# The last layer norm's output: the third row block summed by TensorE, copied and stored by ScalarE

## Chip, cores and metric

One core of a Trainium2 chip. The metric is device time in microseconds (us) of one execution of the program; lower is better. Engines: TensorE (PE for its matmuls, PEld for its weight loads), VectorE (DVE), ScalarE (ACT), GpSimd (POOL), SyncE (SP, which here only issues DMAs).

## The reference

One inference step of a decoder layer for two request groups, 256 prompt tokens and 8 x 4 sample tokens, D_MODEL 2048: layer norm, a token mixer (gated short convolution and gated linear attention), layer norm, a squared-ReLU MLP, and a last layer norm. Only the end matters here:

```python
h = layer_norm(ALPHA * h + mix, ln1_w[l], ln1_b[l])
f = jnp.square(jax.nn.relu(h @ w1[l])) @ w2[l]
h = layer_norm(ALPHA * h + f, ln2_w[l], ln2_b[l])
```

with `layer_norm(x, w, b) = (x - mean) * rsqrt(var + EPS) * w + b` over the 2048 features of a row. Outputs are y_prompt (256 rows) and y_sample (32 rows), and four state arrays that are stored long before the end.

## The kernel before, in words

All weights are streamed once through four SBUF slots and multiplied on TensorE in an fp32r high and low part (three matmuls per product, lines 369 to 371). Features lie on the partitions, and the 288 output rows (N) are the moving columns. The program is written out by hand: each engine has its own instruction list, and semaphores (`wait_ge`) order them.

The last layer norm needs rows on the partitions. The 288 rows are three blocks of TT = 96 (NTT = 3): blocks 0 and 1 are prompt rows, block 2 is 64 prompt rows and the 32 sample rows. Features come in four pieces of GW = 512. After each quarter of the last weight product, VectorE adds the residual into `stage` (line 1609), and `row_transposes` (line 401 is its matmul) turns the quarter into PSUM banks gbank 0 to 2, one for each row block. VectorE takes statistics from them (`row_stats_of`, line 1430) and writes `yrow = bank * ln_w` (`scale_rows`, line 1440). So at the end yrow holds x * w, not yet divided by the deviation.

The output is y = rstd * (x * w) + (rstd * -mean) * w + b. The last two terms are a product with few rows: nb_parts holds -mean * rstd in two fp32r parts and ones, five columns for each row block; ln_parts holds five rows made of w and b. What happens after the last row transposes, in order:

- VectorE: three statistics, `aggregate()` (mean and variance, lines 1505 and 1507).
- GpSimd: `inverse_deviation`, rstd = var ** -0.5 (line 1857), which raises `row_scale`.
- VectorE: nbias and nb_parts (lines 1638 to 1642), then `scale_rows(NB - 1)`, three pieces.
- TensorE: waits for nb_parts, transposes it into gbank 3 (line 401), ScalarE copies it to nb_cols (line 1127), and TensorE multiplies nb_cols and ln_parts, a "shift" matmul of 96 x 512 for each piece (line 806).
- VectorE: for each of the twelve pieces one `scalar_tensor_tensor`, y = yrow * rstd + shift bank (line 1649), which raises `yb_ready`.
- SyncE: for each piece a store (line 473); for block 2 a second one with the sample rows (line 475).

The twelve pieces go feature quarter by feature quarter, three row blocks in each:

```python
PIECES = [(t, slice(q * GW, (q + 1) * GW)) for q in range(D // GW) for t in range(NTT)]
shift_bank = [*bank, *gbank[0:3]]
```

There are seven shift banks, so from the eighth piece on TensorE waits for an earlier piece's sum. At the kernel's start TensorE multiplies a 128 x 128 tile of fp32 ones, `keep_clock(48)`, later `keep_clock(6)` (line 489) and twice four of the same (line 543).

Of the kernel before, what the change touches and what calls it, by code (L numbers as in the profile page):

```python
# [27 lines left out]
ACT = mybir.ActivationFunctionType  # L28
AX_X = mybir.AxisListType.X

P = 128
D = 2048
KT = D // P
META, SEQ = 16, 256
# [12 lines left out]
GW = 512  # L47
NB = GW // P
# [9 lines left out]
TT = 96  # L58
NTT = N // TT
# [22 lines left out]
WA_LO = 32  # L82
WA_W = WA_LO + RANK
S0_SLOTS = 3
WARM_FIRST, WARM_NEXT, WARM_BETWEEN = 48, 6, 4
PIECE_SEQS = {5: [0, 1, 2], 6: [3, 4, 5], 7: [6, 7]}
READ_AFTER = [SLOTS - 1, SLOTS, SLOTS + 2]
UPDATE_AFTER = [SLOTS + 3, UNITS, UNITS + 2]
# [3 lines left out]
def build(nc, x_prompt, x_sample, state_conv, state_gla, meta, ln_in_w, ln_in_b, w_in, conv_w,  # L92
# [3 lines left out]
    with ExitStack() as ctx:  # L96
# [5 lines left out]
        def sem(name):  # L102
            return ctx.enter_context(nc.semaphore(name))
# [8 lines left out]
        ident = sb("ident", [P, P])  # L112
        ones = sb("ones", [P, P])
# [5 lines left out]
        rstd = sb("rstd", [P, NTT])  # L119
# [161 lines left out]
        shift_full = sem("shift_full")  # L281
        lnrow_landed = sem("lnrow_landed")
        yb_ready = sem("yb_ready")
        out_stored = sem("out_stored")

        waits_alone = sem("waits_alone")
# [39 lines left out]

        PIECES = [(t, slice(q * GW, (q + 1) * GW)) for q in range(D // GW) for t in range(NTT)]
        shift_bank = [*bank, *gbank[0:3]]


        def split_hi(act, g, i, with_k=None):
# [85 lines left out]
        @block.sync  # L417
        def _(sp):

            sp.dma_start(xrow[0:META, 2, :], x_prompt[0, 2 * P - META:SEQ, :]).then_inc(x_landed[2], 16)  # L420
            sp.dma_start(xrow[META:META + DEC, 2, :], x_sample.rearrange("a b d -> (a b) d")).then_inc(x_landed[2], 16)
            sp.dma_start(xrow[0:META, 0, :], meta).then_inc(x_landed[0], 16)
            sp.dma_start(xrow[META:P, 0, 0:D // 2], x_prompt[0, 0:P - META, 0:D // 2]).then_inc(x_landed[0], 16)
            sp.dma_start(xrow[META:P, 0, D // 2:D], x_prompt[0, 0:P - META, D // 2:D]).then_inc(x_half_landed[0], 16)
            sp.dma_start(xrow[:, 1, 0:D // 2], x_prompt[0, P - META:2 * P - META, 0:D // 2]).then_inc(x_landed[1], 16)
            sp.dma_start(xrow[:, 1, D // 2:D], x_prompt[0, P - META:2 * P - META, D // 2:D]).then_inc(x_half_landed[1], 16)

            for src, at, rows in [(ln_in_w, P_INW, 16), (ln_in_b, P_INB, 16), (ln1_w[0], P_LW, 16), (ln1_b[0], P_LB, 16),
                                  (b_a2[0], P_BA, 8), (gn_w[0], P_GN, 4)]:
                sp.dma_start(prow[at:at + rows, :], src.rearrange("(r c) -> r c", c=P)).then_inc(prow_landed, 16)  # L430
            sp.dma_start(prow[P_CW:P_ALL, :], conv_w[0].rearrange("w (r c) -> (w r) c", c=P)).then_inc(prow_landed, 16)
            def load_unit(u, slot, src):
                sp.wait_ge(lo_ready, u + 1)
                alone(sp)
                sp.dma_start(raw[:, slot, :, :], src.rearrange("(k p) c -> p k c", p=P))\
                    .then_inc(raw_landed[slot], 16)

            def load_group(g, w, row0, col, before_third=None):
                for i in range(UNITS):
                    if i == 2 and before_third is not None:  # L440
                        before_third()
                    load_unit(UNITS * g + i, i % SLOTS, w[bass.ds(row0 + i * UK * P, UK * P), bass.ds(col, GW)])

            def load_wa1():
                sp.dma_start(wa1[:, :, :], w_in[:, WA:WA + P].rearrange("(k p) c -> p k c", p=P))\
                    .then_inc(wa1_landed, 16)

            for h in range(HEADS):
                for j, first in enumerate([CC, None, WV, CX, CB, WGA, WG, WGB]):
                    if first is not None:  # L450
                        load_group(HG * h + j, w_in, 0, first + h * GW, load_wa1 if h == 0 and j == 0 else None)
                        continue
                    for i in range(UNITS):
                        s, rows = i % SLOTS, slice(i * UK * P, (i + 1) * UK * P)
                        sp.wait_ge(lo_ready, UNITS * (HG * h + j) + i + 1)
                        sp.dma_start(raw[:, s, :, 0:DK], w_in[rows, bass.ds(WQ + h * DK, DK)]
                                     .rearrange("(k p) c -> p k c", p=P)).then_inc(raw_landed[s], 16)
                        sp.dma_start(raw[:, s, :, DK:GW], w_in[rows, bass.ds(WK + h * DK, DK)]
                                     .rearrange("(k p) c -> p k c", p=P)).then_inc(k_landed[s], 16)
            for j in range(0, NB):  # L460
                load_group(WO_G + j, w_o, 0, j * GW)
            for b in range(0, FB):
                for j in range(0, NB):
                    load_group(w1_group(b, j), w1, 0, b * D + j * GW)
                for j in range(0, NB):
                    load_group(w2_group(b, j), w2, b * D, j * GW)


            for m, (t, c) in enumerate(PIECES):
                sp.wait_ge(yb_ready, m + 1)  # L470
                a, e = t * TT, (t + 1) * TT
                n_prompt = min(e, SEQ) - a
                sp.dma_start(y_prompt[0, a:a + n_prompt, c], yrow[0:n_prompt, t, c]).then_inc(out_stored, 16)
                if n_prompt < TT:
                    sp.dma_start(y_sample.rearrange("a b d -> (a b) d")[:, c],
                                 yrow[n_prompt:TT, t, c]).then_inc(out_stored, 16)
            sp.wait_ge(out_stored, 16 * (D // GW) * (NTT + 1))
            for s in range(S0_SLOTS):
                sp.wait_ge(s0_stored[s], 1 + 16 * HEADS * len(range(s, NSEQ, S0_SLOTS)))
            sp.wait_ge(S_stored, 1 + 16 * HEADS)  # L480
            sp.wait_ge(tail_stored, 1 + 32 * HEADS)
# [3 lines left out]
        def _(pe):  # L485
# [303 lines left out]
                            between=lambda: row_transposes(pe, None, w2_group(LAST_B, j - 1), row_bank_free(j - 2)))  # L789
            row_transposes(pe, None, END_G, row_bank_free(NB - 2))  # L790

            pe.wait_ge(nb_parts_ready, 1)
            for t in range(NTT):
                last = transpose(gbank[3][0:5, t * TT:(t + 1) * TT], nb_parts[0:TT, t, :].bitcast(F32), TT)
# [3 lines left out]
            for m, (t, c) in enumerate(PIECES):  # L798
                k = m % len(shift_bank)
                if k == m and k < NB:  # L800
                    pe.wait_ge(bank_free[k], bank_frees(END_G))
                elif k == m:
                    pe.wait_ge(row_scaled, NTT * (NB - 1) + k - NB + 1)
                else:
                    pe.wait_ge(yb_ready, m - len(shift_bank) + 1)
                nc.tensor.matmul(shift_bank[k][0:TT, :], nb_cols[:, t * TT:(t + 1) * TT], ln_parts[:, c],
                                 start=True, stop=True).then_inc(shift_full, 1)


        @block.scalar  # L810
        def _(act):
# [311 lines left out]
                    split_hi(act, g + 1, i)  # L1123
            for i in range(SLOTS, UNITS):
                split_hi(act, END_G, i)
            act.wait_ge(nb_cols_full, 1)
            nc.scalar.activation(nb_cols[:, :], gbank[3][0:5, 0:N], ACT.Copy).then_inc(nb_cols_ready, 1)


        @block.vector  # L1130
        def _(dve):
# [301 lines left out]
                    else:  # L1433
                        stat.then_inc(rows_seen, 1)

            def scale_rows(m):

                c = bass.ds(m * GW, GW)
                for t in range(NTT):
                    nc.vector.tensor_tensor(yrow[0:TT, t, c], gbank[t][0:TT, :], ln_w_row[0:TT, c], ALU.mult)\  # L1440
                        .then_inc(row_scaled, 1)

# [60 lines left out]
            def aggregate():  # L1503
                for t in range(NTT):
                    last = nc.vector.bn_aggr(mv[0:TT, t, :], stats[0:TT, t, :, :].rearrange("p q s -> p (q s)"))
                chain(last)
                nc.vector.tensor_scalar(var[0:TT, :], mv[0:TT, :, 1], EPS, None, ALU.add).then_inc(row_stats, 1)
# [121 lines left out]
            for i in range(SLOTS, UNITS):  # L1629
# [4 lines left out]
            row_stats_of(NB - 1, lambda t: full2[t] + NB, False)  # L1634
            dve.wait_ge(rows_seen, NTT * NB)
            aggregate()
            dve.wait_ge(row_scale, 4)
            chain(nc.vector.scalar_tensor_tensor(out=nbias[0:TT, :], in0=mv[0:TT, :, 0], scalar=-1.0, in1=rstd[0:TT, :],
                                                 op0=ALU.mult, op1=ALU.mult))
# [1 line left out]
            chain(nc.vector.tensor_copy(nb_parts[0:TT, :, 0], nbias[0:TT, :]))  # L1641
            nc.vector.tensor_tensor(nb_parts[0:TT, :, 1], nbias[0:TT, :], nb_parts[0:TT, :, 0].bitcast(F32),
                                    ALU.subtract).then_inc(nb_parts_ready, 1)
            scale_rows(NB - 1)
            dve.wait_ge(row_scaled, NTT * NB)
            for m, (t, c) in enumerate(PIECES):
                y = yrow[0:TT, t, c]
                dve.wait_ge(shift_full, m + 1)
                nc.vector.scalar_tensor_tensor(out=y, in0=y, scalar=rstd[0:TT, t:t + 1],  # L1649
                                               in1=shift_bank[m % len(shift_bank)][0:TT, :],  # L1650
                                               op0=ALU.mult, op1=ALU.add).then_inc(yb_ready, 1)
# [280 lines left out]
```

## Time and profile before

| | us |
|---|---|
| median of 3 runs | 1914.62 (1914.61 to 1915.1) |
| the profiled execution, its own time | 1914.64 |
| its span in the profile | 1912.9 |
| TensorE busy | 1898.1 (99%) |
| VectorE busy | 1042.1 (54%) |
| ScalarE busy | 797.8 (42%) |
| mean granted TensorE clock | 0.997 |

The span is the time from the first to the last instruction in the trace; the execution's own time includes what lies around it. A matmul's record ends when its result is out, so records of matmuls in a row overlap: what counts is the distance of their starts. One fp32 matmul can be more than one record. The timeline merges neighbouring instructions of a line: its second column is the time from the first start to the last end.

### The profile page before, as it was taken

The numbers are of one execution on the slowest core, as the hardware profiler recorded it, in microseconds if no ns is written. First come the engines' busy times: TensorE is split into PE (matmuls) and PEld (weight loads), VectorE is DVE, ScalarE is ACT, GpSimd is POOL, SyncE is SP. The second block draws the span as 40 slices with busy tenths as digits, with TensorE's granted clock in tenths as the row PEclk, the third lists the DMA queues.
The fourth block names the chain that finished last, engine by engine and source line by source line (L and its number), as shares of the span: only waits on it lengthen the run. The fifth ranks groups of instructions, "written<-read, shape, count | busy, mean of one in ns | idle before, by whom it ended". The sixth has DMA issues, their size and how long they took to land.

```text
span 1912.9 us, 35544 instructions
## 1 busy us (share of the span) xinstructions
PE 1898.1 (99%) x15224; PEld 1852.5 (97%) x15224; DVE 1042.1 (54%) x1209; ACT 797.8 (42%) x1058; POOL 313.0 (16%) x403
## 2 busy tenths in 40 slices
PE   9999999999999999999999999999999999999997
PEld 8999999999999999999999999999999999999996
DVE  6556555564555644565466775444544454445555
ACT  5543445434454345543353453333333333333331
POOL 3230203212032120321100121001100010001400
PEclk9999999999999999999999999999999999999998
DMA  6655765457655576546654555555555555555542
GB/s 200 187 155 144 241 217 159 147 151 246 210 158 151 159 239 210 154 145 186 211 183 155 163 168 166 166 166 165 168 168 166 168 166 168 166 164 167 166 157 80
DMA packets 176340, 330.32 MB, mean 173 GB/s; under 512 B 11124, under 2 KB 29920, under 8 KB 176008
## 3 DMA queue, kind: packets, MB, share of 16 engines
q1 hardware_dynamic: 161016, 291.21, 50.2%
q10 hardware_dynamic: 9968, 19.16, 2.9%
q0 software_dynamic: 5200, 17.69, 2.8%
q8 instruction: 120, 1.97, 0.4%
q14 instruction: 36, 0.29, 0.0%
HBM read 306.59 MB, written 21.38 MB: 171 GB/s over the span
## 4 chain that ended last, share of the span: by engine, by line
PE 93%; issue 5%; DVE 1%; POOL 1%; ACT 0%; POOLq 0%; DVEq 0%
PE bank L369 28%; PE bank L371 28%; PE bank L370 28%; PE gbank L401 2%; PE gbank L581 2%; PE gbank L594 1%; PE gbank L489 1%; DVE yrow L1649 0%; PE gbank L565 0%; POOL x_hi L1902 0%; PE gbank L734 0%; PE gbank L574 0%; PE gbank L655 0%; PE gbank L553 0%; POOL x_hi L1898 0%
## 5 line engine op out<-in xcount | busy, mean ns | idle before, releaser
L349 DVE TENSOR_TENSOR w_lo<-raw,w_hi 128x1024 fp32r<-128x1024 f32 x544 | 707.4, 1303 | 804.8 <-ACT w_hi L344 804.6
L344 ACT ACTIVATE w_hi<-raw 128x1024 fp32r<-128x1024 f32 x544 | 574.1, 1058 | 919.0 <-PE bank L371 915.2
L369 PE MATMUL bank<-x_hi,w_hi 128*128 128x288 f32 (+2 forms) x3072 | 914.6, 298 | 0.6 <-DVE w_lo L349 0.6
L370 PE MATMUL bank<-x_lo,w_hi 128*128 128x288 f32 (+2 forms) x3072 | 909.7, 296 | 0.0
L371 PE MATMUL bank<-x_hi,w_lo 128*128 128x288 f32 (+2 forms) x3072 | 907.4, 295 | 0.0
L369 PEld LDWEIGHTS bank<-x_hi,w_hi 128*128 128x128 f32 x3072 | 577.2, 188 | 11.0 <-issue 8.2
L370 PEld LDWEIGHTS bank<-x_lo,w_hi 128*128 128x128 f32 x3072 | 577.4, 188 | 3.2 <-issue 1.9
L371 PEld LDWEIGHTS bank<-x_hi,w_lo 128*128 128x128 f32 x3072 | 576.6, 188 | 0.0
L369 PE MATMUL bank<-f_hi,w_hi 128*128 128x288 f32 x1280 | 378.9, 296 | 0.6 <-issue 0.6
L371 PE MATMUL bank<-f_hi,w_lo 128*128 128x288 f32 x1280 | 379.4, 296 | 0.0
L370 PE MATMUL bank<-f_lo,w_hi 128*128 128x288 f32 x1280 | 373.4, 292 | 0.0
L370 PEld LDWEIGHTS bank<-f_lo,w_hi 128*128 128x128 f32 x1280 | 243.9, 191 | 0.0
L369 PEld LDWEIGHTS bank<-f_hi,w_hi 128*128 128x128 f32 x1280 | 240.5, 188 | 0.7 <-issue 0.7
L371 PEld LDWEIGHTS bank<-f_hi,w_lo 128*128 128x128 f32 x1280 | 239.9, 187 | 0.0
L1879 POOL CAST f_hi<-pair 128x1152 fp32r<-128x1152 f32 x16 | 18.3, 1146 | 614.5 <-DVE pair L1582 608.3
L1743 POOL TENSOR_SCALAR kms<-kstk,segmask 96x256 fp32r<-96x256 f32 x32 | 29.5, 923 | 238.6 <-PE gbank L581 154.6
L1881 POOL TENSOR_TENSOR f_lo<-pair,f_hi 128x1152 fp32r<-128x1152 f32 x16 | 56.9, 3555 | 1.3
L1778 POOL TENSOR_TENSOR lev<-lev,QK 128x152 f32<-128x152 f32 (+1 forms) x56 | 37.4, 668 | 67.1 <-ACT lev L922 50.9
L1779 POOL TENSOR_TENSOR lev<-lev,QK 128x152 f32<-128x152 f32 (+1 forms) x56 | 47.4, 847 | 0.0
L1239 DVE SCALAR_TENSOR_TENSOR S<-S,ebl,gbank 128x512 f32<-128x512 f32 x64 | 44.8, 741 | 0.0
L1735 POOL DMA_DIRECT2D S<-in_state_gla x32 | 24.2, 759 | 45.7 <-DVE a1T L1185 31.9
L1098 ACT ACTIVATE pair<-bank 128x288 f32<-128x288 f32 x60 | 24.4, 407 | 14.0 <-PE bank L371 14.0
(259 smaller groups left out, 949.3 us busy)
## 6 DMA issues: line engine op xcount, KB each, us to landing
raw<-in_w SPq DMA_DIRECT2D x256, 512.0 KB, 3.7
raw<-in_w_in SPq DMA_DIRECT2D x224, 512.0 KB, 3.7
out<-S ACTq DMA_DIRECT2D x36, 512.0 KB, 4.9
raw<-in_w_in SPq DMA_DIRECT2D x64, 256.0 KB, 3.1
S<-in_state_gla POOLq DMA_DIRECT2D x32, 512.0 KB, 6.6
raw<-in_w_o SPq DMA_DIRECT2D x32, 512.0 KB, 3.8
out<-yrow SPq DMA_DIRECT2D x8, 192.0 KB, 2.5
xrow<-in_x_prompt SPq DMA_DIRECT2D x2, 512.0 KB, 7.8
```

The lines of the kernel that those rows point to most:

```text
L344: nc.scalar.activation(w_hi[:, s, :, :], raw[:, s, :, :], ACT.Copy).then_inc(hi_ready, 1)
L349: nc.vector.tensor_tensor(w_lo[:, s, :, :], raw[:, s, :, :], w_hi[:, s, :, :].bitcast(F32), ALU.subtract).then_inc(lo_ready, 1)
L369: nc.tensor.matmul(out, wh, a_hi[:, kt, c0:c1], start=(kt == 0), stop=False)
L370: nc.tensor.matmul(out, wh, a_lo[:, kt, c0:c1], start=False, stop=False)
L371: last = nc.tensor.matmul(out, wl, a_hi[:, kt, c0:c1], start=False, stop=(kt == KT - 1))
L401: return nc.tensor.transpose(out, in_, ident[0:rows, 0:rows])
L581: nc.tensor.matmul(gbank[1 + d][:, :], keys[:, d, :], vals, start=True, stop=True)\
L1239: nc.vector.scalar_tensor_tensor(out=S0[:, s, d, :], in0=S0[:, s, d, :], scalar=ebl[:, d, 3 + i:4 + i], in1=gbank[1 + d][:, :], op0=ALU.mu ...
L1743: nc.gpsimd.tensor_scalar(kms[:, i % 2, :, :], kstk[:, :, :], segmask[0:96, i:i + 1], None, ALU.mult)\
L1778: nc.gpsimd.tensor_tensor(x[:, :, 0:L], x[:, :, 0:L], k[:, :, 0:L], ALU.mult)
L1779: last = nc.gpsimd.tensor_tensor(x[:, :, L:2 * L], x[:, :, L:2 * L], q[:, :, L:2 * L], ALU.mult)
L1881: nc.gpsimd.tensor_tensor(f_lo[:, f, :], pair[:, 1, :, :], f_hi[:, f, :].bitcast(F32), ALU.subtract)\
```

## The change

Block 2 (the third row block, `ACT_T`) of each feature quarter is no longer summed by VectorE. TensorE adds rstd * yrow into the shift bank itself, with a second matmul whose weights are a 96 x 96 diagonal of the inverse deviations and whose 512 moving columns are yrow (both fp32). ScalarE makes the diagonal from the identity once GpSimd's power is there, copies each finished bank to yrow (raising the new `ya_ready`) and issues the prompt store of that piece itself; SyncE keeps the sample store and the stores of blocks 0 and 1. VectorE scales block 2 of the last quarter before it waits for GpSimd, the other two after nb_parts. And TensorE multiplies the tile of ones 34 times between the last row transposes and the wait for nb_parts. The diff without the semaphores' allocation:

```diff
-WARM_FIRST, WARM_NEXT, WARM_BETWEEN = 48, 6, 4
+WARM_FIRST, WARM_NEXT, WARM_BETWEEN, WARM_TAIL = 48, 6, 4, 34
...
         shift_bank = [*bank, *gbank[0:3]]
+        ACT_T = NTT - 1
+        LAST_SCALED = [ACT_T, *range(ACT_T)]
+
+        def y_finished(m):
+
+            t = PIECES[m][0]
+            same = sum((u == ACT_T) == (t == ACT_T) for u, _ in PIECES[:m + 1])
+            return (ya_ready if t == ACT_T else yb_ready), same
...
             for m, (t, c) in enumerate(PIECES):
-                sp.wait_ge(yb_ready, m + 1)
+                sp.wait_ge(*y_finished(m))
                 a, e = t * TT, (t + 1) * TT
                 n_prompt = min(e, SEQ) - a
-                sp.dma_start(y_prompt[0, a:a + n_prompt, c], yrow[0:n_prompt, t, c]).then_inc(out_stored, 16)
+                if t != ACT_T:
+                    sp.dma_start(y_prompt[0, a:a + n_prompt, c], yrow[0:n_prompt, t, c]).then_inc(out_stored, 16)
                 if n_prompt < TT:
                     sp.dma_start(y_sample.rearrange("a b d -> (a b) d")[:, c],
                                  yrow[n_prompt:TT, t, c]).then_inc(out_stored, 16)
...
             row_transposes(pe, None, END_G, row_bank_free(NB - 2))
 
+            for _ in range(WARM_TAIL):
+                nc.tensor.matmul(gbank[3][:, 0:P], ones[:, :], ones[:, :], start=True, stop=True)
             pe.wait_ge(nb_parts_ready, 1)
...
-                    pe.wait_ge(row_scaled, NTT * (NB - 1) + k - NB + 1)
+                    pe.wait_ge(row_scaled, NTT * (NB - 1) + LAST_SCALED.index(k - NB) + 1)
                 else:
-                    pe.wait_ge(yb_ready, m - len(shift_bank) + 1)
-                nc.tensor.matmul(shift_bank[k][0:TT, :], nb_cols[:, t * TT:(t + 1) * TT], ln_parts[:, c],
-                                 start=True, stop=True).then_inc(shift_full, 1)
+                    pe.wait_ge(*y_finished(m - len(shift_bank)))
+                last = nc.tensor.matmul(shift_bank[k][0:TT, :], nb_cols[:, t * TT:(t + 1) * TT], ln_parts[:, c],
+                                        start=True, stop=(t != ACT_T))
+                if t == ACT_T:
+                    pe.wait_ge(rstd_diag_ready, 1)
+                    pe.wait_ge(row_scaled, NTT * (c.start // GW + 1))
+                    last = nc.tensor.matmul(shift_bank[k][0:TT, :], diag[0:TT, 0, 0, :], yrow[0:TT, t, c],
+                                            start=False, stop=True)
+                last.then_inc(shift_full, 1)
...
+            act.wait_ge(row_scale, 4)
+            nc.scalar.activation(diag[0:TT, 0, 0, :], ident[0:TT, 0:TT], ACT.Copy, scale=rstd[0:TT, ACT_T:NTT])\
+                .then_inc(rstd_diag_ready, 1)
             act.wait_ge(nb_cols_full, 1)
             nc.scalar.activation(nb_cols[:, :], gbank[3][0:5, 0:N], ACT.Copy).then_inc(nb_cols_ready, 1)
+            for m, (t, c) in enumerate(PIECES):
+                if t != ACT_T:
+                    continue
+                act.wait_ge(shift_full, m + 1)
+                nc.scalar.activation(yrow[0:TT, t, c], shift_bank[m % len(shift_bank)][0:TT, :], ACT.Copy)\
+                    .then_inc(ya_ready, 1)
+                act.wait_ge(*y_finished(m))
+                act.dma_start(y_prompt[0, t * TT:SEQ, c], yrow[0:SEQ - t * TT, t, c]).then_inc(out_stored, 16)
...
-            def scale_rows(m):
+            def scale_rows(m, blocks=range(NTT)):
...
-                for t in range(NTT):
+                for t in blocks:
...
             aggregate()
+            scale_rows(NB - 1, LAST_SCALED[:1])
             dve.wait_ge(row_scale, 4)
...
-            scale_rows(NB - 1)
+            scale_rows(NB - 1, LAST_SCALED[1:])
             dve.wait_ge(row_scaled, NTT * NB)
             for m, (t, c) in enumerate(PIECES):
+                if t == ACT_T:
+                    continue
```

TensorE's list after the last row transposes, before the change (L401 transposes, L806 is the shift matmul; shapes are those of the output):

```order
L401 MATMUL gbank<-ident,stage 96x128 x2
L401 MATMUL gbank<-ident,nb_parts 5x96 [waits nb_parts_ready]
L401 MATMUL gbank<-ident,nb_parts 5x96 x2
L806 MATMUL bank<-x_lo,nb_cols 96x512 [waits bank_free0,ln_parts_landed,nb_cols_ready]
L806 MATMUL bank<-x_lo,nb_cols 96x512 [waits bank_free1]
L806 MATMUL bank<-x_lo,nb_cols 96x512 [waits bank_free2]
L806 MATMUL bank<-x_lo,nb_cols 96x512 [waits bank_free3]
L806 MATMUL gbank<-x_lo,nb_cols 96x512 [waits row_scaled] x3
L806 MATMUL bank<-x_lo,nb_cols 96x512 [waits yb_ready] x4
```

And now (line numbers of the changed kernel; L819 is the shift matmul, L824 the one with the diagonal; ln_parts goes by the name of its buffer, x_lo):

```order
L411 MATMUL gbank<-ident,stage 96x128 x2
L804 MATMUL gbank<-ones 128x128 x34
L411 MATMUL gbank<-ident,nb_parts 5x96 [waits nb_parts_ready]
L411 MATMUL gbank<-ident,nb_parts 5x96 x2
L819 MATMUL bank<-x_lo,nb_cols 96x512 [waits bank_free0,ln_parts_landed,nb_cols_ready]
L819 MATMUL bank<-x_lo,nb_cols 96x512 [waits bank_free1]
L819 MATMUL bank<-x_lo,nb_cols 96x512 [waits bank_free2]
L824 MATMUL bank<-yrow,diag 96x512 [waits row_scaled,rstd_diag_ready]
L819 MATMUL bank<-x_lo,nb_cols 96x512 [waits bank_free3]
L819 MATMUL gbank<-x_lo,nb_cols 96x512 [waits row_scaled] x2
L824 MATMUL gbank<-yrow,diag 96x512 [waits row_scaled,rstd_diag_ready]
```

The 34 matmuls of ones stand ahead of the wait for nb_parts, and every third shift matmul is followed by a matmul with the diagonal.

SyncE's list at the same place, now (before, each group had a third L473 store and no wait ahead of the sample store):

```order
L484 DMA out<-yrow 96x512 [waits yb_ready] x2
L486 DMA out<-yrow 32x512 [waits ya_ready]
L484 DMA out<-yrow 96x512 [waits yb_ready] x2
L486 DMA out<-yrow 32x512 [waits ya_ready]
L484 DMA out<-yrow 96x512 [waits yb_ready] x2
```

The store of the sample rows now waits for ScalarE's copy, and the next quarter's stores stand behind it.

## Rows read from the trace of the kernel before

**Rows 1.** The page: the span, and TensorE's line of section 1.

```profile
span 1912.9 us, 35544 instructions
PE 1898.1 (99%) x15224; PEld 1852.5 (97%) x15224; DVE 1042.1 (54%) x1209; ACT 797.8 (42%) x1058; POOL 313.0 (16%) x403
```

**Rows 2.** Timeline of the end: start us, us, engine, line, operation, count.

```profile
1893.75 1.47 PE L401 MATMUL gbank<-ident,stage 128*96 128x128 f32 x12
...
1897.76 0.88 POOL L1857 TENSOR_TENSOR rstd<-var,minus_half 96x3 f32<-96x3 f32 x1 [86.55 <-DVE var L1507]
...
1899.21 1.88 DVE L1440 TENSOR_TENSOR yrow<-gbank,ln_w_row 96x512 f32<-96x512 f32 x3
...
1899.35 0.41 PE L401 MATMUL gbank<-ident,nb_parts 96*5 96x96 f32 x3 [4.12 <-DVE nb_parts L1642]
...
1900.25 2.02 PE L806 MATMUL bank<-x_lo,nb_cols 5*96 5x512 f32 x4 [0.49 <-ACT nb_cols L1127]
...
1901.12 2.72 DVE L1649 SCALAR_TENSOR_TENSOR yrow<-yrow,rstd,bank 96x512 f32<-96x512 f32 x4
...
1908.37 0.74 DVE L1649 SCALAR_TENSOR_TENSOR yrow<-yrow,rstd,gbank 96x512 f32<-96x512 f32 x1
```

**Rows 3.** The same timeline, SyncE's store issues: the first, one later group, the last.

```profile
1901.89 1.86 SPq L473 DMA_DIRECT2D out<-yrow  x3
...
1906.52 1.42 SPq L473 DMA_DIRECT2D out<-yrow  x3
...
1910.07 0.60 SPq L475 DMA_DIRECT2D out<-yrow  x1
```

**Rows 4.** Windows (last columns: clock, DMA share, GB/s); SyncE's queue: packets, MB, share.

```profile
1902.50:1903.00 0.50, 0.50 0.52 139
...
1906.00:1906.50 0.50, 0.50 0.99 328
...
1907.50:1908.00 0.50, 0.50 1.02 320
...
1911.50:1912.00 0.50, 0.50 0.41 135
...
q1 hardware_dynamic: 1408, 2.36, 59.2%
...
10.00:11.00 1.00, 1.00 (x12) 1.00 (x11) 0.95 (x3) 1.00 (x2) 0.00 (x0) 1.00 1.03 389
```

**Rows 5.** Timeline of TensorE near the kernel's start: multiplications of ones and what follows.

```profile
15.78 1.60 PE L489 MATMUL gbank<-ones 128*128 128x128 f32 x12
17.22 1.69 PE L401 MATMUL gbank<-ident,xrow 128*128 128x128 f32 x9
18.84 1.16 PE L543 MATMUL gbank<-ones 128*128 128x128 f32 x8
19.83 1.13 PE L401 MATMUL gbank<-ident,xrow 128*128 128x128 f32 x6
```

**Rows 6.** Timeline of TensorE at full clock: matmuls of 512 columns, fp32, then fp32r.

```profile
230.25 1.88 PE L734 MATMUL gbank<-S,qh 128*128 128x512 f32 x4
231.97 1.88 PE L581 MATMUL gbank<-vtok,ktok 128*128 128x512 f32 x4
...
252.17 0.62 PE L581 MATMUL gbank<-vstk,kms 96*128 96x512 f32 x2
```

**Rows 7.** Timeline of TensorE's weight loads between two shift matmuls of the end.

```profile
1901.64 0.27 PEld L806 LDWEIGHTS gbank<-x_lo,nb_cols 5*96 5x96 f32 x1 [0.16 <-issue]
...
1902.07 0.27 PEld L806 LDWEIGHTS gbank<-x_lo,nb_cols 5*96 5x96 f32 x1 [0.16 <-issue]
```

**Rows 8.** ScalarE's groups by form: busy us, mean ns of one.

```profile
L1007 ACT ACTIVATE vstk<-gbank 96x512 fp32r<-96x512 f32 x4 | 2.3, 576 | 0.0
```

**Rows 9.** Windows of TensorE alone: stretch, length, busy (records), clock, DMA share, GB/s.

```profile
1900.00:1900.25 0.25, 0.00 (x1) 0.69 0.00 0
1900.25:1905.75 5.50, 5.43 (x12) 0.50 0.43 121
```

More of the change, by code:

```diff
@@ L283, in build @@
         yb_ready = sem("yb_ready")
+        ya_ready = sem("ya_ready")
+        rstd_diag_ready = sem("rstd_diag_ready")
         out_stored = sem("out_stored")
```

## The prediction

> **What bounds the kernel now.** The page comes first: TensorE is busy for 1898.1 us of a span of 1912.9 us [rows 1], and the change leaves all of that alone. It touches what comes after the last weight matmul. So I read the timeline from there to the end. The last feature-to-row transposes run from 1893.75 to 1895.22, then TensorE has nothing to do until the nb_parts transposes at 1899.35; in between lie VectorE's statistics and GpSimd's power (1897.76 to 1898.64). ScalarE copies the columns, the twelve shift matmuls start at 1900.25, and VectorE scales the last three row pieces (1899.21 to 1901.09) and then runs twelve final sums, 1901.12 to 1909.11 [rows 2]. One final sum is (1909.11 - 1901.12) / 12 = 0.666 us. So the tail is bound by **VectorE**: TensorE, in row order behind it, is through earlier. Behind VectorE, SyncE issues sixteen stores, the first at 1901.89, the last at 1910.07 for 0.60 us [rows 3], and the span ends 2.83 us after that last issue began. The windows show a second limit close behind: the 2.36 MB of the twelve pieces flow from about 1902.75 to about 1911.75, and in the densest half microseconds the 16 DMA engines are at 0.99 and 1.02 with 328 and 320 GB/s [rows 4].
>
> The sum below is made against the profiled execution: 1914.64 us, span 1912.9, so 1.74 us lie around the span. The median of the runs, 1914.62, is the same within 0.02. A measurement of this kernel tells about 0.2%, 3.8 us, from no change: faster means below 1910.8, slower above 1918.45.
>
> **The change part by part.**
>
> *Four final sums leave VectorE, one scaling moves.* 4 x 0.666 = 2.66 us go. The scaling of block 2 (1.88 / 3, 0.63 us [rows 2]) moves ahead of the wait for GpSimd's power, whose 0.88 us hide it. Taken alone, VectorE would start its sums at 1900.5 and finish eight of them at 1905.8, 3.3 us earlier. If the power came later because of the scaling, up to 0.63 us, the next step would hide that too.
>
> *34 multiplications of ones stand ahead of the nb_parts transposes, in order on TensorE.* The kernel has the same instruction at its start. In the program lines 489 and 543 are 6 and 4 matmuls in a row; the trace has 12 and 8 records for them, so **each is two records**. From the start of each group to the next instruction: 17.22 - 15.78 = 1.44 us for 12, 19.83 - 18.84 = 0.99 us for 8 [rows 5]. Four more records cost 0.45, so 0.112 us each. 34 matmuls are 68 records: 0.99 + 60 x 0.112 = 7.7 us. The hole is 1899.35 - 1895.06 (the twelve transposes, 1.47 us with the last record's 0.27, start 0.109 apart; the last at 1894.95, the ones 0.11 later) = 4.3 us. They overrun it by **3.4 us**: the nb_parts transposes start at about 1902.76 instead of 1899.35. Bounds: at the pace of the last transposes, 0.109 a record, the overrun is 3.1; at the 8-record mean, 0.124, it is 4.1. I take the steady pace, since 60 of 68 records are steady. This step is on the path: transposes, ScalarE's copy (queued behind nothing, the diagonal being made by 1899), then the first shift matmul 0.90 us later as now, at 1903.66 instead of 1900.25.
>
> *TensorE's pieces.* A shift matmul has 512 columns in one record. At half clock two of them start 1902.07 - 1901.64 = 0.43 apart [rows 7], so at full clock 0.21; the two records of a like matmul that span 0.62 us at full clock [rows 6] leave room for a little more, and I take 0.22. The added matmul with the diagonal is fp32, 96 x 512; the nearest is the 128 x 512 fp32 matmul, four records (two matmuls) in 231.97 - 230.25 = 1.72, so 0.86 each [rows 6]. Three blocks take 3 x 0.22 + 0.86 = 1.52, four times that 6.1 us. Below, the diagonal could cost one pass like the shift, 0.22 (then SyncE's queue limits instead, see next); above, at half clock, twice 0.86. With 0.16 to drain (1.88 - 3 x 0.43 = 0.59 for the last record [rows 6], less 0.43), the last piece is full at 1909.9. VectorE, with 2 x 0.666 per 1.52, keeps up; its first sum ends near 1904.9, and the first store goes out there, 3.0 us later than the 1901.89 of before.
>
> *ScalarE and the stores.* Each third-block piece is one copy from PSUM, 0.58 us (the 96 x 512 copy [rows 8]), a wait of ScalarE for its own copy, and a store issue of some 0.45, as on SyncE; 1.1 us per 1.52, so it keeps up. Nothing waits behind it. SyncE issues 12 stores instead of 16, but its sample store waits for ScalarE's copy and holds the next two: per three pieces 2 x 0.43 + 0.60 + gaps = 1.6 us against TensorE's 1.52 [rows 3]. From 1904.9 its last store starts at 1910.6 by either count (queue: 1904.9 + 3 x 1.6 + 0.9; copy: 1909.9 + 0.6 and two hand-overs). That is 0.55 later than 1910.07. With no other limit: 1914.64 + 0.55 = 1915.2.
>
> *The transfers.* The same 2.36 MB would now be offered in 6.1 instead of 8.0 us: 387 GB/s where the rows saturate at 320 to 328. At 325 GB/s they need 7.3 us where they took 9.0 [rows 4]. The first data come 3.0 us later, the last then 3.0 - (9.0 - 7.3) = 1.3 us later. This is later than the 0.55 of the issue, so it decides: 1914.64 + 1.3 = 1915.9. Bounds: 0.55 if nothing saturates, as the loads at the kernel's start came to 389 GB/s [rows 4]; 3.0 us if the transfers run no faster than now, 1917.6. I take the two dense windows, for they are the same stores: **1915.9 us**. The Trainium skill (DMA: Bandwidth & Descriptors, Issuing engines are not separate DMA queues) says that stores issued from several engines share the same 16 DMA engines and only save issue time; by that rule ScalarE's queue brings no bandwidth and 1915.9 stands, without it 1915.2. No row here has both queues storing at once.
>
> **The clock.** It is granted at 1.00 (2.4 GHz) until about 1900.1 (0.69 is the mean of the quarter to 1900.25) and at 0.50 (1.2 GHz) from then on, after TensorE stood idle from 1895.22 to 1899.35; through 5.43 us of back-to-back shift matmuls it does not come back [rows 9]. With the ones multiplied, TensorE is busy without a break up to 1903, then has a gap of half a microsecond. I take full clock for the pieces. The Trainium skill (TensorE: Matmul & The Clock Gate, Part 1: The HAM clock gate) says that sustained matmul activity releases the throttle and idleness brings it back; by that rule the clock holds through the pieces. The row above differs: matmuls with five rows of weights did not lift it. If they do not count as work, only the diagonal ones hold it, and the first rival follows.
>
> **The rivals.**
> 1. *The clock falls during the pieces* (the ones do not hold it): slower. Shift matmuls at half clock start 0.43 apart [rows 7], a diagonal one takes 1.72: 4 x (3 x 0.43 + 1.72) = 12.0 instead of 6.1, +5.9 over the 1915.2 of the issue chain (the transfers are then not dense), 1921.1 if the clock is lost from the first piece, 1918.1 if from the middle, 1916.7 if for the last quarter. Above 1918.45, slower, it decides if over 3.3 of the 6.1 us still lie ahead when it falls. For it speaks the missing return in [rows 9]; against it, that the ones end only 0.9 us before the first piece and that over half of TensorE's time in each group of three pieces is the fp32 matmul of 96 rows. Chance 0.14, of which 0.08 beyond 1918.45.
> 2. *The ones cost nothing*: if one record a matmul were enough, 34 x 0.112 = 3.8 us fit the hole, the transposes stay at 1899.35, and all is 3.4 us earlier: 1915.9 - 3.4 = 1912.5. That is the gain of VectorE's share less what the transfers take back. Against it stand the 12 and 8 records of [rows 5]. Chance 0.05. It would still be within 0.2%. Only both this and stores without saturation (1911.8) come near 1910.8.
> 3. *The transfers do not saturate*: 1915.2, inside the forecast's own range.
>
> **How the numbers follow.** Forecast (overrun of 3.4, full clock, transfers dense): 0.80, likeliest 1915.9; own bounds 1914.9 (overrun 3.1, no saturation) to 1917.6 (transfers at the pace of now). Clock rival 0.14, ones hidden 0.05, anything else 0.01. The range takes in the late, mild end of the clock rival: **1914.6 to 1917.7**, leaving out some 0.05 below and 0.10 above. Faster by over 0.2%: 0.02. Slower: 0.08. Within: 0.90.
>
> **What would show it.** Right: 68 records of ones after 1895.06 with no gap, ending near 1902.7; the nb_parts transposes 3.4 us later than now though nb_parts is ready at the old time; granted clock 1.00 beyond 1903; four diagonal matmuls of about 0.86; DMA share near 1.0 to the end; a last store that waits behind others. Wrong: nb_parts transposes before 1901; a granted clock of 0.50 before 1906; a diagonal matmul over 1.2 us; or stores that land as fast as they are issued while DMA share stays below 0.9.

## The result, and the profile after

The changed kernel takes 1919.91 us (median of 12 runs, 1918.05 to 1920.97), the kernel before 1914.99 (12 runs): ratio **1.0024, 95% interval 1.0017 to 1.0032**. It is slower, by 4.9 us, where 1915.9 was forecast (1914.6 to 1917.7) and no measurable change. The profiled execution took 1919.4 us, its span is 1917.6 against 1912.9 [rows 1].

The timeline of the end of the changed kernel, all engines without the weight loads, answers to [rows 2, 3]:

```profile
1893.69 1.04 PE L411 MATMUL gbank<-ident,stage 128*96 128x128 f32 x8
...
1894.56 7.76 PE L804 MATMUL gbank<-ones 128*128 128x128 f32 x68
...
1897.26 0.88 POOL L1890 TENSOR_TENSOR rstd<-var,minus_half 96x3 f32<-96x3 f32 x1 [86.54 <-DVE var L1537]
...
1898.63 0.16 DVE L1673 TENSOR_TENSOR nb_parts<-nbias,nb_parts 96x3 fp32r<-96x3 f32 x1
...
1902.16 0.41 PE L411 MATMUL gbank<-ident,nb_parts 96*5 96x96 f32 x3
...
1903.06 0.93 PE L819 MATMUL bank<-x_lo,nb_cols 5*96 5x512 f32 x3 [0.49 <-ACT nb_cols L1149]
...
1903.92 1.10 PE L824 MATMUL bank<-yrow,diag 96*96 96x512 f32 x2
...
1904.95 0.47 PE L819 MATMUL bank<-x_lo,nb_cols 5*96 5x512 f32 x1
...
1905.81 1.51 PE L824 MATMUL gbank<-yrow,diag 96*96 96x512 f32 x2
...
1907.24 0.74 PE L819 MATMUL gbank<-x_lo,nb_cols 5*96 5x512 f32 x1
...
1908.77 2.02 PE L824 MATMUL bank<-yrow,diag 96*96 96x512 f32 x2
...
1910.72 1.17 PE L819 MATMUL bank<-x_lo,nb_cols 5*96 5x512 f32 x2
...
1911.49 1.40 DVE L1682 SCALAR_TENSOR_TENSOR yrow<-yrow,rstd,bank 96x512 f32<-96x512 f32 x2 [2.07 <-PE bank L819]
...
1912.24 2.02 PE L824 MATMUL gbank<-yrow,diag 96*96 96x512 f32 x2
...
1914.30 0.59 ACT L1154 ACTIVATE yrow<-gbank 96x512 f32<-96x512 f32 x1 [2.88 <-PE gbank L824]
1914.92 0.32 SPq L486 DMA_DIRECT2D out<-yrow  x1
```

The weight part ended 0.50 us earlier in this execution (GpSimd's power starts at 1897.26, before at 1897.76 [rows 2]), so I count from that instruction. nb_parts is ready at 1898.79, but 68 records of ones hold TensorE until 1902.16: its transposes come 4.90 us after the power's start, before 1.59, so **3.31 us later**. The first shift matmul follows 0.90 us behind, as before. Then the four groups of pieces start at 1903.06, 1904.95, 1907.24 and 1910.72 and end at 1914.26: 1.89, 2.29, 3.48 and 3.54 us, together **11.20 us** where the prediction had 6.25 with the drain. The last store starts 17.66 us after the power, before 12.31. VectorE now waits for TensorE (2.07 us ahead of its last two sums), and so does ScalarE (2.88). TensorE is the bound of the tail.

The windows of TensorE (columns as in [rows 9]) show why the groups grow:

```profile
1902.25:1906.25 4.00, 3.51 (x13) 1.00 0.23 66
1906.25:1906.50 0.25, 0.25 (x2) 0.73 0.89 246
1906.50:1914.50 8.00, 7.76 (x11) 0.50 0.77 225
```

The granted clock is 1.00 behind the ones, falls at about 1906.4 (the mean of that quarter is 0.73), while TensorE is busy with the second diagonal matmul, and stays at 0.50 (1.2 GHz).

The weight loads of the same stretch show the second reason, in the first group, at full clock:

```profile
1903.06 0.47 PEld L819 LDWEIGHTS bank<-x_lo,nb_cols 5*96 5x96 f32 x3 [0.73 <-ACT nb_cols L1149]
1903.92 0.24 PEld L824 LDWEIGHTS bank<-yrow,diag 96*96 96x96 f32 x2 [0.39 <-issue]
1904.95 0.15 PEld L819 LDWEIGHTS bank<-x_lo,nb_cols 5*96 5x96 f32 x1 [0.79 <-issue]
```

The loads of shift weights come ahead of the running matmul, but the load of the diagonal's weights starts only at 1903.92, after 0.39 us of idle time that no semaphore explains, and the next shift's load waits likewise (0.79).

### The profile page after: what moved, and what is told of

Read it like the earlier page. It is cut to its first block, busy times and chain, and to the rows that moved or that the text cites. A ratio compares the mean times of both kernels' runs of the same rounds, so it can differ in the third digit from the quotient of the medians.

```text
span 1917.6 us, 35701 instructions
## 1 busy us (share of the span) xinstructions
PE 1910.8 (100%) x15300; PEld 1859.9 (97%) x15300; DVE 1040.1 (54%) x1205; ACT 800.4 (42%) x1063; POOL 313.4 (16%) x403
## 4 chain that ended last, share of the span: by engine, by line
PE 99%; DVE 1%; issue 0%; ACT 0%; POOL 0%; POOLq 0%
PE bank L379 30%; PE bank L381 30%; PE bank L380 30%; PE gbank L411 2%; PE gbank L592 2%; PE gbank L605 1%; PE gbank L500 1%; PE gbank L804 0%; PE gbank L576 0%; PE gbank L745 0%; PE gbank L585 0%; PE gbank L666 0%; PE gbank L564 0%; PE gbank L633 0%; DVE w_lo L359 0%; PE gbank L743 0%
```

## The experiments

The theory from the two traces, called A, has three costs: the overrun of the ones, the fall of the clock, and a wait of TensorE between 5-row and 96-row matmuls. All times below are medians beside the kernel before in the same session; its medians there were 1915.1 to 1915.3.

**1. The ones taken away.**

```diff
-WARM_FIRST, WARM_NEXT, WARM_BETWEEN, WARM_TAIL = 48, 6, 4, 34
+WARM_FIRST, WARM_NEXT, WARM_BETWEEN, WARM_TAIL = 48, 6, 4, 0
```

> The changed kernel without the 34 multiplications of ones. Theory A (three costs: the ones overrun their hole by 3.3 us, the clock falls behind them, and a switch between the 5-row and the 96-row matmul costs some 0.37 us a group): the first shift matmul comes 3.3 us earlier, but the clock falls before it, so all four groups of pieces take 3.47 us as the last two did in the changed kernel: 13.9 us instead of 11.2. Net -0.6 us: about 1919.3. Theory B (only the overrun costs): 1916.6. Theory C (the ones are what holds the clock and are worth their time): slower than the changed kernel, 1921 or more.

Measured: 1919.91 us, ratio to before 1.0025 (1.0015 to 1.0035), the same as with 34 and nearest to theory A (1919.3). TensorE's timeline and windows:

```profile
1899.55 0.41 PE L411 MATMUL gbank<-ident,nb_parts 96*5 96x96 f32 x3 [4.12 <-DVE nb_parts L1673]
1900.45 1.59 PE L819 MATMUL bank<-x_lo,nb_cols 5*96 5x512 f32 x3 [0.49 <-ACT nb_cols L1149]
...
1903.92 0.74 PE L819 MATMUL bank<-x_lo,nb_cols 5*96 5x512 f32 x1
...
1912.39 2.02 PE L824 MATMUL gbank<-yrow,diag 96*96 96x512 f32 x2
```

```profile
1899.50:1900.00 0.50, 0.41 (x3) 0.98 0.00 0
1900.00:1915.00 15.00, 13.96 (x20) 0.50 0.52 144
```

The pieces start without the overrun, but the clock is at 0.50 from 1900 on: 1900.45 to 1914.41, 13.96 us. On TensorE the ones buy 2.8 us of clock and pay 3.3 us of delay.

**2. 18 ones, which fit the hole.** The same line with 18.

> The changed kernel with 18 multiplications of ones, 36 records of 0.112 us, 4.0 us, which fit between the last transposes and nb_parts. Theory A: no overrun, first shift matmul 3.3 us earlier and at full clock; the clock falls as long after the ones as it did in the changed kernel, so somewhat under two groups run at full clock (1.89 us each) and the rest at half (3.47 each): about 1916.6. Theory B (only the overrun costs): the same 1916.6. If the pieces themselves hold the clock: four groups in 7.6 us, about 1913.

Measured: 1916.3 us, 1.0004 (0.9995 to 1.0013), 3.6 less than with 34 or with none. Its windows:

```profile
1900.00:1902.50 2.50, 2.30 (x7) 1.00 0.04 11
1902.50:1902.75 0.25, 0.25 (x3) 0.89 0.94 238
1902.75:1912.00 9.25, 9.25 (x14) 0.50 0.75 210
```

The clock holds for a little over the first group and falls at about 1902.7, with TensorE busy since 1900.20. So in the traced executions with 34 and with 18 ones the pieces did not hold the clock. But the runs with 18 are of two kinds. Seven have a mean granted clock of 0.997 or 0.998, as the traced one, and took 1916.08 to 1917.57 us (median 1916.76). Four have 0.999 or 1.0 and took 1914.45 to 1914.83. A mean of 0.999 over 1912 us leaves at most 5.7 us at half clock, so in these four the clock held into the last groups at least; there is no trace of them. Even they took 1914.6, not the 1913 that was expected if the clock holds: something else ends the kernel then. Theories A and B had the same number here; B, only the overrun, had fallen with the first experiment.

**3. The ones alone, in the kernel before.** 34, and 18:

```diff
+            for _ in range(34):
+                nc.tensor.matmul(gbank[3][:, 0:P], ones[:, :], ones[:, :], start=True, stop=True)
             pe.wait_ge(nb_parts_ready, 1)
```

> The kernel before with 34 multiplications of ones ahead of the nb_parts transposes, nothing else changed. Theory A: the first shift matmul comes 3.3 us later, VectorE, which now starts its sums at 1901.1, starts them at about 1904.1; twelve sums follow as before: +3.0 us, 1917.9. If the ones cost nothing: 1915.0.

Measured: 1918.18 us, 1.0016 (1.0007 to 1.0025): +2.9 us. The overrun is real and on the path without any of the rest.

> The kernel before with 18 multiplications of ones, which fit the hole. VectorE binds there, so no change: 1914.6 to 1915.2. Its trace shows whether twelve shift matmuls with five rows hold the clock: theory A expects the granted clock to fall during or soon after them, some 4 to 5 us after the last of the ones; if such matmuls count as work, it stays until VectorE's last sums.

Measured: 1914.76 us, 0.9998 (0.999 to 1.0007). No change, as expected. The clock fell as theory A expected, too: in the trace it is 1.00 to 1903.75, 0.68 in the quarter behind it and 0.50 from 1904.00 on, while the shift matmuls, which started at 1900.33, were still running.

**4. Is the wait between matmuls a matter of rows?** In the version with 18 ones, the diagonal's matmul multiplies 32 of its 96 rows (BLOCK is 32), so two thirds of the third block's rows come out without x * w * rstd.

```diff
-                    last = nc.tensor.matmul(shift_bank[k][0:TT, :], diag[0:TT, 0, 0, :], yrow[0:TT, t, c],
+                    last = nc.tensor.matmul(shift_bank[k][0:TT, :], diag[0:BLOCK, 0, 0, :], yrow[0:BLOCK, t, c],
```

> The changed kernel with 18 multiplications of ones, and the matmul with the diagonal multiplying only 32 of its 96 rows, so that rows 32 to 95 of the third block leave out x * w * rstd. Theory A (TensorE waits for the array to drain when it goes from a 5-row to a 96-row matmul and back): with 32 rows the wait goes, a group takes 3 x 0.23 + 0.86, near 1.55 us at full clock instead of 1.89, and near 3.0 at half instead of 3.47; one or two groups at full clock, the rest at half: 1.6 us less than the 1916.3 of the kernel with 18 ones, 1914.7. Rival (the wait comes from going between fp32r and fp32, or from the added semaphore waits): groups stay at 1.89 and 3.47, 1916.3.

Measured: 1915.01 us, 1.3 less than with all rows, near the 1914.7 of theory A. All ten runs have a mean clock of 0.997 or 0.998; against the seven such runs with all rows it is 1.75 less. Its weight loads, and its diagonal matmuls:

```profile
1900.06 0.47 PEld L819 LDWEIGHTS bank<-x_lo,nb_cols 5*96 5x96 f32 x3 [0.73 <-ACT nb_cols L1149]
1900.61 0.38 PEld L824 LDWEIGHTS bank<-yrow,diag 32*96 32x96 f32 x2
1901.27 0.16 PEld L819 LDWEIGHTS bank<-x_lo,nb_cols 5*96 5x96 f32 x1 [0.27 <-issue]
```

```profile
1900.84 1.02 PE L824 MATMUL bank<-yrow,diag 32*96 32x512 f32 x2
...
1902.39 1.52 PE L824 MATMUL gbank<-yrow,diag 32*96 32x512 f32 x2
...
1904.99 1.91 PE L824 MATMUL bank<-yrow,diag 32*96 32x512 f32 x2
...
1907.98 1.91 PE L824 MATMUL gbank<-yrow,diag 32*96 32x512 f32 x2
```

With 32 rows the diagonal's load starts in line with the others, with no idle time, and the next shift's load after 0.27 us instead of 0.79, though the types and semaphores are the same as with 96. The first two diagonal matmuls, at full clock, start 1.55 us apart, in the changed kernel 1.89 (1903.92 and 1905.81). Those of the third and fourth group, at half clock, start 2.99 apart, with 96 rows 3.47 (1908.77 and 1912.24 above). So the wait comes from the 96 rows beside the 5, not from the change of type or the semaphores: a change between 5 and 32 rows has little of it. No run shows row counts between 32 and 96.

**5. A version that avoids both costs**, with the diagonal's matmuls first and 17 ones. On TensorE, in part:

```diff
+            scaled_part(0)
             pe.wait_ge(nb_parts_ready, 1)
...
             last.then_inc(nb_cols_full, 1)
+            scaled_part(1)
             pe.wait_ge(nb_cols_ready, 1)
...
                 if t == ACT_T:
+                    shift_part(bank[q], t, c, False).then_inc(shift2_full, 1)
+                    if q == 1:
+                        scaled_part(2)
+                        scaled_part(3)
+                    continue
```

`scaled_part(q)` is the diagonal's matmul, now the first into bank q; `shift_part` adds the shift matmul.

> A rearranged version: 17 multiplications of ones, then the diagonal's matmuls of the first two feature quarters where TensorE waits for nb_parts and for ScalarE's copy (each starts its own bank), the shift matmuls of two quarters behind them, then the other two diagonal matmuls, then the other shifts; blocks 0 and 1 go round four banks. From the measured durations: shifts begin at 1900.7 on the time line of the kernel before, first sum of VectorE at 1901.1, eight sums end near 1906.8, ScalarE's last copy near 1907, SyncE's last store starts near 1907.4 instead of 1910.07: 2.6 us less, 1912.4. If the transfers saturate at 325 GB/s as the prediction had it: they need 7.3 us from 1902.7, against 9.0 from the same time now, so no more than 1.7 us less: 1913.4.

Measured: 1916.09 us, 1.0003 (0.9994 to 1.0012). No gain at all. TensorE's window, a window of the transfers, VectorE's last four sums, and SyncE's timeline:

```profile
1899.50:1906.75 7.25, 7.18 (x23) 1.00 0.36 99
```

```profile
1904.50:1912.50 8.00, 0.65 0.91 257
```

```profile
1905.62 2.72 DVE L1698 SCALAR_TENSOR_TENSOR yrow<-yrow,rstd,gbank 96x512 f32<-96x512 f32 x4 [0.64 <-PE gbank L817]
```

```profile
1903.03 1.00 SPq L486 DMA_DIRECT2D out<-yrow  x2
...
1906.01 1.02 SPq L488 DMA_DIRECT2D out<-yrow  x1
1907.07 1.07 SPq L486 DMA_DIRECT2D out<-yrow  x2
1908.19 1.46 SPq L488 DMA_DIRECT2D out<-yrow  x1
1909.69 1.42 SPq L486 DMA_DIRECT2D out<-yrow  x2
1911.16 0.43 SPq L488 DMA_DIRECT2D out<-yrow  x1
```

TensorE keeps full clock through all its pieces and is through at 1906.7; VectorE's last sum ends at 1908.3. But the store issues stretch, one of them to 1.46 us, and the DMA engines are at 0.91 with 257 GB/s over eight microseconds. GpSimd's power starts at 1898.17 here, so the first store is issued 0.73 us later behind it than in the kernel before, and the last one 0.68 later, although VectorE ends 1.2 us sooner. This points to the transfers, which the prediction put at 325 GB/s; experiment 6 tests it.

> The rearranged version without the multiplications of ones. Theory A: the clock falls near 1900.1 as in the kernel before, behind it shifts take 0.43 us and diagonal matmuls 1.75 to 1.9: TensorE's last piece near 1911 instead of 1906, the last store near 1911.8: 1.7 us more than the kernel before, 1916.8. If the clock is worth nothing here: the same as with 17 ones, 1912.4.

Measured: 1919.81 us (1917.07 to 1920.9), 1.0022 (1.0014 to 1.0031): 3.7 us more than with 17 ones, and 3.0 more than expected. Its profiled execution, at 1917.12, is near its fastest, and there the clock comes back:

```profile
1898.75:1899.00 0.25, 0.25 (x1) 0.90 0.00 0
1899.00:1902.25 3.25, 3.25 (x7) 0.50 0.00 0
1902.25:1902.50 0.25, 0.25 (x1) 0.77 0.00 0
1902.50:1909.00 6.50, 5.09 (x17) 1.00 0.61 173
```

Between 1899 and 1902.3 TensorE ran two diagonal matmuls and the three transposes of nb_parts. This execution has a mean clock of 0.998, and so has one other run, with 1917.07. The other nine have 0.995 or 0.996 and took 1919.4 to 1920.9: a mean of 0.995 over 1918 us is at least 17 us at half clock, nearly all from 1899 to the end. There the clock came back late or not at all, and the median is theirs.

**6. Do the transfers set the end?** In the version with 17 ones, the prompt store of the second block is left out:

```diff
-                if t != ACT_T:
+                if t == 0:
                     sp.dma_start(y_prompt[0, a:a + n_prompt, c], yrow[0:n_prompt, t, c]).then_inc(out_stored, 16)
...
```

> The rearranged version with 17 multiplications of ones, leaving out the four prompt stores of the second row block (0.79 of 2.36 MB), so that those rows of y_prompt are not written. Theory D (the transfers set the end: 2.36 MB take 9.3 us from the first packet in every kernel so far, and SyncE's issues stretch to over 1 us each behind them): 1.57 MB take 6.2 us, then the last copy of ScalarE (1907.8 in the rearranged version) and its store decide: 3 us less than with all stores, 1913. Rival (the stores cost what their issue costs, and the long issues come from somewhere else): four issues of 0.45 us less, 1914.3 at the earliest.

Measured: 1912.79 us, 0.9988 (0.9979 to 0.9997), 3.3 less than with all stores. Theory D holds; four store issues less alone would have given 1914.3 at the earliest. In SyncE's timeline the issues are short again:

```profile
1905.95 0.32 SPq L486 DMA_DIRECT2D out<-yrow  x1
1906.61 0.32 SPq L488 DMA_DIRECT2D out<-yrow  x1
1907.27 0.32 SPq L486 DMA_DIRECT2D out<-yrow  x1
1907.92 0.31 SPq L488 DMA_DIRECT2D out<-yrow  x1
```

**7. Larger rows in the stores**, in the kernel before (the second run adds the ones and an early scaling):

```diff
-        PIECES = [(t, slice(q * GW, (q + 1) * GW)) for q in range(D // GW) for t in range(NTT)]
+        PIECES = [(t, slice(q * GW, (q + 1) * GW)) for t in range(NTT) for q in range(D // GW)]
...
             for m, (t, c) in enumerate(PIECES):
-                sp.wait_ge(yb_ready, m + 1)
+                if m % 2 == 0:
+                    continue
+                sp.wait_ge(yb_ready, m + 1)
+                c = slice(c.start - GW, c.stop)
...
```

> The kernel before with the twelve pieces taken row block by row block, and a store for two pieces at once: 8 stores, rows of 4 KB instead of 16 stores with rows of 2 KB. If the transfers bind by bytes (theory D), the first data come 0.67 us later and the same 9.2 us follow: about 1915.8, no better than before. If they bind by packets of 2 KB, half of them halves the time and VectorE's last sum decides: the last two stores start 0.4 us earlier, 1914.3.

Measured: 1915.28 us, 1.0001 (0.9992 to 1.001). Its stores, in one window:

```profile
1905.00:1914.00 9.00, 0.50 0.88 262
```

9.0 us for the same bytes at 262 GB/s: twice the row length does not make them faster.

> The same with pairs, with 18 multiplications of ones in the hole and one of the last three scalings ahead of the wait for GpSimd. The first shift matmul is full at 1900.7 instead of 1901.0 and VectorE's scalings end at 1900.55 instead of 1901.1: the twelve sums start 0.37 us earlier than in the kernel before. Theory D: 1915.4; if packets bind: 1913.9.

Measured: 1915.11 us, 0.9999 (0.999 to 1.0008). Between its two expectations for the pairs, the one by bytes (1915.4, against 1913.9 by packets) is met within the noise. No version measured here that writes all outputs beats the kernel before.

## Why the prediction was wrong

- **The ones overrun their hole: right.** Two records a matmul, 68 in all, 0.112 apart; 3.4 us predicted, 3.31 in the trace, 2.9 in the times of the kernel before with the ones alone. Rival 2, that they cost nothing, is out.
- **"I take full clock for the pieces": wrong, the step that failed first.** Rival 1 came, with a chance of 0.14. The clock fell at 1906.4, in the second group. The groups cost 11.20 us; four at the first group's 1.89 with the drain would be 7.7, so the fall cost 3.5 us on TensorE. In the kernel's time it cost less: ten of the twelve runs have a mean clock of 0.997 or 0.998 and a median of 1919.96, two have 0.999 and 1.0 and took 1918.05 and 1918.28, 1.8 us less (the runs with 18 ones differ by 2.2). The trace of before had given a warning, and the text had named it: the clock did not come back through 5.43 us of shift matmuls [rows 9]. More weight was given to the Trainium skill (TensorE: Matmul & The Clock Gate, Part 1: The HAM clock gate), by which sustained matmul activity releases the throttle. Where the Trainium skill and the rows differed, the rows were right in the trace: TensorE was busy for 7.76 of 8.00 us and stayed at half clock.
- **"Three blocks take 1.52 us": mis-sized, 1.89.** The matmuls alone were priced rightly; the wait at each change between 5 and 96 rows was not in any row that the text read. It is 0.37 us a group at full clock, 1.5 us in all, and experiment 4 shows that it is nearly gone when the diagonal has 32 rows.
- **The transfers: mis-sized, the second step that failed.** 325 GB/s came from two half microseconds. Over eight microseconds with both SyncE and ScalarE issuing they do 257, with SyncE alone and longer rows 262, so 2.36 MB take some 9 us in each; the upper bound, "no faster than now" (3.0 us, 1917.6), was nearer than the 1.3 us taken. In the profiled execution they do not bind, since TensorE is slower still. In the two runs that kept the clock they would: these are 3.1 to 3.3 us above before, about the late start of the first store, where the issue chain with the change of rows gives only 2.0 (0.55 + 1.5 - 0.1). The four runs with 18 ones that kept the clock, without the late start, are at 1914.6. There is no trace of these runs, so this is argued from their times and not shown. If it is right, full clock alone would not have saved the forecast: 1918.05 and 1918.28 lie above its range, too.
- **VectorE's relief: right in size, worth nothing.** Eight sums instead of twelve, one scaling hidden by GpSimd's power, no new wait there before the pieces. ScalarE's copies (0.59 us) and its store issues kept up as predicted. That "the tail is bound by VectorE" did not hold: in the rearranged version its last sum ends 10.2 us behind the power's start instead of 11.35, and the last store starts later.
- **The sum in the profiled execution.** From the start of the power to the last store, +0.55 us was predicted from the issues and +5.35 measured: groups +4.95 (1.5 for the change of rows, 3.5 for the clock), the overrun 0.1 less than predicted.

What stays open: why two runs in twelve, and four in eleven with 18 ones, kept the clock with the same instructions, and what in the rearranged version holds it: the order of the matmuls or the filled gap ahead of the first shift. No run separates these.

## What to carry to other kernels

Count filler matmuls in records and microseconds against the hole they fill, since they stand in order ahead of the work they are to help: 34 of them overran by 3.3 us, 18 did not. Before work is taken from the engine that ends last, ask what would end the stage without it: here the stores, 9 us for 2.36 MB from the first packet on, left nothing to gain, which a version without a third of them showed at once. Look at the clock of each run before taking a median: here one kernel's runs were of two kinds, 2.2 us apart. And read a transfer rate from a stretch of several microseconds in which work is always waiting, not from its best half microsecond.

## What the hardware did that was not expected

- A busy TensorE can lose its clock: the granted clock fell from 1.00 to 0.50 during groups of three 5-row shift matmuls and one 96-row fp32 matmul, with and without an overrun (at 1906.4 and at 1902.7), and during shift matmuls alone (at 1903.8). Some runs of the same kernels kept it (two of twelve, four of eleven, by their mean clock). With the diagonal matmuls two at a time, the first ones in TensorE's waits, it held through 7.18 busy microseconds, and all eleven runs have a mean of 0.998 or 0.999.
- Between 5 and 96 weight rows TensorE did not load the next weights ahead of the running matmul: the load of the diagonal's weights came after 0.39 us of idle time at full clock, with 32 rows after none, the shift's load behind it after 0.79 and 0.27. A group of four matmuls costs 1.89 us instead of 1.55, at half clock 3.47 instead of 2.99.
- A store's issue, 0.32 to 0.6 us on SyncE, grew to 1.46 us in the version whose transfers set the end, was 0.31 to 0.36 without a third of the bytes, and holds what stands behind it in SyncE's list.
